# Expert FFN on one core: gate and up with the weight tiles stationary instead of the tokens

## What was changed

Gate and up get the weight tiles (128x128) stationary and the tokens moving. The tokens' high and low parts lie side by side in one tile `xs`, so that one matmul with `wh` moves 192 columns and gives both wh x xh and wh x xl, in two halves of the accumulator; a second matmul, with `wl`, moves the 96 high columns into the first half. The hidden block comes out with hidden units on partitions, so the transposes into `phid` are gone. ScalarE copies one half of the accumulator out, VectorE adds the other; SiLU, the product and the split follow in SBUF. Down's weights are read with rows in another order, in runs of 4 KB instead of 8 KB.

```diff
-    rows = w[0, bass.ds(e, 1), :, :].rearrange("o (p k) n -> p (o k) n", p=P)
+    order = "o (p k) n -> p (o k) n" if j < 4 else "o (k p) n -> p (o k) n"
+    rows = w[0, bass.ds(e, 1), :, :].rearrange(order, p=P)
...
-        xh = [c.sb(ctx, f"{tag}_xh{s}", [P, KD * BLK], F32R) for s in range(2)]
-        xl = [c.sb(ctx, f"{tag}_xl{s}", [P, KD * BLK], F32R) for s in range(2)]
+        xs = [c.sb(ctx, f"{tag}_xs{s}", [P, KD, 2, BLK], F32R) for s in range(2)]
...
-        pg = c.ps(ctx, tag + "_pg", [BLK, BANK])
-        pu = c.ps(ctx, tag + "_pu", [BLK, BANK])
+        pg = c.ps(ctx, tag + "_pg", [P, 2 * BANK])
+        pu = c.ps(ctx, tag + "_pu", [P, 2 * BANK])
...
@@ ScalarE, step @@
                     if shift != CLOSING:
-                        for kind in GATE:
-                            high(N, u, kind + shift)
+                        high(N, u, GATE[0] + shift)
+                    if shift != FIRST:
+                        act.wait_ge(S["unit_used"], used(N - 1, UP[1], shift_of(N - 1) if isinstance(N, int) else INNER))
+                        act.wait_ge(S["h_done"], N)
+                        nc.scalar.activation(by_spot(low_u), sides(pu[:])[1], ACT.Copy).then_inc(S["u_copied"], 1)
+                        act.wait_ge(S["g_summed"], N + 1)
+                        nc.scalar.activation(act_g[:], act_g[:], ACT.Silu).then_inc(S["silu_done"], 1)
+                    if shift != CLOSING:
+                        high(N, u, GATE[1] + shift)
                         x_high(N, u)
...
                     if shift != FIRST:
+                        act.wait_ge(S["h_done"], N + 1)
+                        if not (isinstance(N, int) and N == 1):
+
+                            act.wait_ge(S["unit_used"], used(N - 1, DOWN[1]))
+                        nc.scalar.activation(hh[:], hid[:], ACT.Copy).then_inc(S["h_hi"], 1)
                         for kind in DOWN:
                             high(N, u, kind + shift)
                     if shift != CLOSING:
                         act.wait_ge(S["unit_used"], used(N, GATE[1], shift))
-                        act.wait_ge(S["h_done"], N + 1)
-                        nc.scalar.activation(act_g[:], pg[:], ACT.Silu).then_inc(S["silu_done"], 1)
...
+                        act.wait_ge(S["g_summed"], N + 1)
+                        nc.scalar.activation(by_spot(low_g), sides(pg[:])[1], ACT.Copy).then_inc(S["g_copied"], 1)
@@ VectorE @@
                 def hidden(k):
...
+                    dve.wait_ge(S["u_copied"], k + 1)
+                    dve.wait_ge(S["h_lo"], k + 1)
+                    nc.vector.tensor_tensor(by_spot(hid), sides(pu[:])[0], by_spot(low_u), ALU.add).then_inc(S["u_summed"], 1)
+                    dve.wait_ge(S["u_summed"], k + 2)
+                    dve.wait_ge(S["silu_done"], k + 1)
+                    nc.vector.tensor_tensor(hid[:], hid[:], act_g[:], ALU.mult).then_inc(S["h_done"], 1)
...
+                        low(N, u, GATE[0] + shift)
                     if shift != FIRST:
                         hidden(N - 1)
                     if shift != CLOSING:
+                        low(N, u, GATE[1] + shift)
                         x_low(N, u)
@@ TensorE, into_hidden @@
                         for b in range(4):
                             k = (kind % 2) * 4 + b
-                            n = slice(b * DE, (b + 1) * DE)
-                            mm = three_passes(nc, out[:], xh[u][:, k * BLK:(k + 1) * BLK], xl[u][:, k * BLK:(k + 1) * BLK],
-                                              wh[s][:, n], wl[s][:, n], k == 0, k == KD - 1)
+                            for m in range(MT):
+                                n = slice(b * DE + m * P, b * DE + (m + 1) * P)
+                                nc.tensor.matmul(out[:, spot(m):spot(m) + 2 * BLK], wh[s][:, n],
+                                                 xs[u][:, k, :, :].rearrange("p c n -> p (c n)"), start=k == 0 and m % 2 == 0, stop=False,
+                                                 skip_group_check=True)
+                                mm = nc.tensor.matmul(out[:, spot(m):spot(m) + BLK], wl[s][:, n], xs[u][:, k, 0, :],
+                                                      start=False, stop=k == KD - 1, skip_group_check=True)
                         mm.then_inc(S["unit_used"], 1)
@@ TensorE, step @@
-                        pe.wait_ge(S["silu_done"], N + 1)
+                        pe.wait_ge(S["g_summed"], N + 1)
                         into_hidden(N, u, pg, GATE, shift)
-                    if shift != FIRST:
                         pe.wait_ge(S["h_done"], N + 1)
-                        pe.wait_ge(S["h_lo"], N)
-                        for t in range(DE // P):
-                            mm = nc.tensor.transpose(phid[:, t * BLK:(t + 1) * BLK], hid[:, t * P:(t + 1) * P],
-                                                     c.ident[0:BLK, 0:BLK])
-                        mm.then_inc(S["h_turned"], 1)
-                    if shift != CLOSING:
                         into_hidden(N, u, pu, UP, shift)
```

More of the change, by code:

```diff
@@ L1249, in experts @@
         xg = [c.sb(ctx, f"{tag}_xg{s}", [BLK, D], F32) for s in range(2)]
-        xh = [c.sb(ctx, f"{tag}_xh{s}", [P, KD * BLK], F32R) for s in range(2)]
-        xl = [c.sb(ctx, f"{tag}_xl{s}", [P, KD * BLK], F32R) for s in range(2)]
+        xs = [c.sb(ctx, f"{tag}_xs{s}", [P, KD, 2, BLK], F32R) for s in range(2)]
         ids = [c.sb(ctx, f"{tag}_ids{s}", [BLK, 1], I32) for s in range(2)]
-        act_g = c.sb(ctx, tag + "_act_g", [BLK, DE], F32)
-        hid = c.sb(ctx, tag + "_hid", [BLK, DE], F32)
+        act_g = c.sb(ctx, tag + "_act_g", [P, DE // P * BLK], F32)
+        hid = c.sb(ctx, tag + "_hid", [P, DE // P * BLK], F32)
+        low_g = c.sb(ctx, tag + "_low_g", [P, DE // P * BLK], F32)
+        low_u = c.sb(ctx, tag + "_low_u", [P, DE // P * BLK], F32)
         hh = c.sb(ctx, tag + "_hh", [P, DE // P * BLK], F32R)
@@ L1257, in experts @@
         ys = [c.sb(ctx, f"{tag}_ys{s}", [BLK, D], F32) for s in range(2)]
-        pg = c.ps(ctx, tag + "_pg", [BLK, BANK])
-        pu = c.ps(ctx, tag + "_pu", [BLK, BANK])
+        pg = c.ps(ctx, tag + "_pg", [P, 2 * BANK])
+        pu = c.ps(ctx, tag + "_pu", [P, 2 * BANK])
         px = c.ps(ctx, tag + "_px", [P, D])
-        phid = c.ps(ctx, tag + "_phid", [P, BANK])
         py = c.ps(ctx, tag + "_py", [BLK, D])
         S = {n: c.sem(f"{tag}_{n}") for n in ("w_hi", "w_lo", "unit_used", "x_turned", "x_hi", "x_lo",
-                                              "silu_done", "h_done", "h_turned", "h_hi", "h_lo",
+                                              "g_copied", "g_summed", "silu_done", "u_copied", "u_summed", "h_done", "h_hi", "h_lo",
                                               "y_copied", "ids_ready", "passed")}
@@ L1268, in experts, with part, spot, sides @@
         stored = [c.sem(f"{tag}_stored{s}") for s in range(2)]
-        def tiles4(ap):
-            return ap.rearrange("p (b n) -> p b n", n=4 * BLK)
+        MT = DE // P
+        def part(slot, lo):
+            return xs[slot][:].rearrange("p (b t) c n -> p b t c n", b=2)[:, :, :, lo, :]
         def banks4(ap):
-            return ap.rearrange("p (b n) -> p b n", n=BANK)[:, :, 0:4 * BLK]
+            return ap.rearrange("p (b n) -> p b n", n=BANK)[:, :, 0:4 * BLK].rearrange("p b (t n) -> p b t n", n=BLK)
+        def spot(m):
+            return m // 2 * BANK + m % 2 * (2 * BLK)
+        def sides(ps):
+            both = ps.rearrange("p (b n) -> p b n", n=BANK)[:, :, 0:4 * BLK].rearrange("p b (m c n) -> p b m c n", m=2, c=2)
+            return both[:, :, :, 0, :], both[:, :, :, 1, :]
+        def by_spot(buf):
+            return buf[:].rearrange("p (b m n) -> p b m n", b=2, m=2)
         FIRST, INNER, CLOSING = (2, 0, -4)
@@ L1375, in x_high @@
                     act.wait_ge(S["x_turned"], N + 2)
-                    nc.scalar.activation(tiles4(xh[u][:]), banks4(px[:]), ACT.Copy).then_inc(S["x_hi"], 1)
+                    nc.scalar.activation(part(u, 0), banks4(px[:]), ACT.Copy).then_inc(S["x_hi"], 1)
                 def y_out(i, u, k, down):
@@ L1418, in _ @@
                 dve.sem_inc(S["x_lo"], 1)
+                dve.sem_inc(S["g_summed"], 1)
+                dve.sem_inc(S["u_summed"], 1)
                 dve.sem_inc(S["h_done"], 1)
@@ L1431, in x_low @@
                     dve.wait_ge(S["x_hi"], N + 1)
-                    nc.vector.tensor_tensor(tiles4(xl[u][:]), banks4(px[:]), tiles4(xh[u][:]).bitcast(F32),
-                                            ALU.subtract).then_inc(S["x_lo"], 1)
+                    nc.vector.tensor_tensor(part(u, 1), banks4(px[:]), part(u, 0).bitcast(F32), ALU.subtract).then_inc(S["x_lo"], 1)
                 def hidden(k):
[L1436 to L1441, removed]
+                    dve.wait_ge(S["u_copied"], k + 1)
[4 more added lines that the diff above has]
+                    nc.vector.tensor_tensor(hid[:], hid[:], act_g[:], ALU.mult).then_inc(S["h_done"], 1)
```

(12 more changed lines are left out.)

## The program it belongs to

```python
def expert_block(args):
    xb, e = args
    return (jax.nn.silu(xb @ w_gate[e]) * (xb @ w_up[e])) @ w_down[e]
```

## Baseline

| | |
|---|---|
| time, median of 3 runs | 1424.87 us (1424.72 to 1427.02) |
| profiled execution, its time | 1424.23 us |
| its span | 1422.5 us |
| PE busy, whole span | 1219.2 us (86%) |
| PEld busy | 919.9 us (65%) |
| DVE busy | 875.8 us (62%) |
| ACT busy | 739.7 us (52%) |
| rounding of weights, ACT, 192 times | 1918 ns each |
| low parts of weights, DVE, 192 times | 2289 ns each |
| gate, up and down matmuls, nine groups of 256 | 392 to 409 ns each, overlapping |

### One profiled run, no edit

How to read it: one execution, slowest core, us unless ns; L and a number is a source line. 1 busy time by engine, 2 the same in 40 slices (tenths; PEclk the granted TensorE clock), 3 DMA queues, 4 the chain that set the end, 5 groups by cost and what they waited for, 6 DMA issues and landing times. The chain is left out here.

```text
span 1422.5 us, 18503 instructions
## 1 busy us (share of the span) xinstructions
PE 1219.2 (86%) x6174; PEld 919.9 (65%) x6174; DVE 875.8 (62%) x951; ACT 739.7 (52%) x850; POOL 149.2 (10%) x140
## 2 busy tenths in 40 slices
PE   3799999999999999699824999999999999999700
PEld 2597678768767876488723666666666666666500
DVE  4334534453455345533375888888888888888525
ACT  5234344344334344522205777777777777777422
POOL 0000000000000000010002111111111111111043
PEclk9999999999999999899956999999999999999855
DMA  4121010111011110454345999999999999999256
GB/s 135 32 75 45 17 44 15 44 31 43 12 35 43 29 44 0 167 182 143 111 192 203 362 398 390 397 392 396 396 388 393 397 396 393 390 399 393 109 161 220
DMA packets 80460, 285.04 MB, mean 200 GB/s; under 512 B 12280, under 2 KB 38904, under 8 KB 55856
## 3 DMA queue, kind: packets, MB, share of 16 engines
q1 hardware_dynamic: 68384, 242.09, 45.0%
q0 software_dynamic: 8464, 30.02, 6.9%
q10 hardware_dynamic: 3584, 12.58, 2.2%
HBM read 255.01 MB, written 29.66 MB: 200 GB/s over the span
## 5 line engine op out<-in xcount | busy, mean ns | idle before, releaser
L1428 DVE TENSOR_TENSOR m_wl<-raw,m_wh 128x2048 fp32r<-128x2048 f32 x192 | 437.3, 2289 | 88.5 <-ACT m_wh L1372 86.2
L1372 ACT ACTIVATE m_wh<-raw 128x2048 fp32r<-128x2048 f32 x192 | 367.7, 1918 | 150.5 <-PE m_py L277 50.7
L289 PE MATMUL a_pj<-zh,a_wh 128*128 128x348 f32 (+1 forms) x432 | 112.0, 358 | 0.0
L289 PE MATMUL a_pj<-zl,a_wh 128*128 128x348 f32 (+1 forms) x432 | 111.8, 358 | 0.0
L289 PE MATMUL a_pj<-zh,a_wl 128*128 128x348 f32 (+1 forms) x432 | 110.7, 355 | 0.0
L275 PE MATMUL m_py<-m_wh,m_hh 128*96 128x512 f32 x256 | 103.6, 405 | 8.2 <-DVE m_hl L1457 8.2
L275 PE MATMUL m_pg<-m_wh,m_xh 128*96 128x512 f32 x256 | 104.6, 409 | 5.8 <-DVE m_xl L1432 4.4
L275 PE MATMUL m_pu<-m_wh,m_xh 128*96 128x512 f32 x256 | 102.6, 401 | 0.0
L277 PE MATMUL m_pg<-m_wh,m_xl 128*96 128x512 f32 x256 | 102.1, 399 | 0.0
L276 PE MATMUL m_py<-m_wl,m_hh 128*96 128x512 f32 x256 | 101.9, 398 | 0.0
L276 PE MATMUL m_pg<-m_wl,m_xh 128*96 128x512 f32 x256 | 101.8, 398 | 0.0
(11 more groups left out here) (259 smaller groups left out, 2139.1 us busy)
## 6 DMA issues: line engine op xcount, KB each, us to landing
raw<-in_w_gate_dram SPq DMA_DIRECT2D x64, 1024.0 KB, 8.1
raw<-in_w_up_dram SPq DMA_DIRECT2D x64, 1024.0 KB, 8.7
raw<-in_w_down_dram SPq DMA_DIRECT2D x64, 1024.0 KB, 7.7
a_raw<-in_w_in_dram SPq DMA_DIRECT2D x26, 512.0 KB, 3.8
yrows<-m_ys ACTq DMA_DIRECT2D x32, 384.0 KB, 7.7
yrows<-o_blank POOLq DMA_DIRECT2D x22, 384.0 KB, 4.5
a_cb<-negcum SPq DMA_DIRECT2D x8, 520.0 KB, 3.8
n_x<-in_x_dram SPq DMA_DIRECT2D x8, 512.0 KB, 3.2
```

What stands on the lines that cost most here:

```text
L289: mm = nc.tensor.matmul(out, w[:, k, 0:m], z[:, k, at:at + n], start=n_pass == 0, stop=n_pass == PASSES - 1)
L1372: nc.scalar.activation(wh[s][:], raw[j][:], ACT.Copy).then_inc(S["w_hi"], 1)
L1428: nc.vector.tensor_tensor(wl[s][:], raw[j][:], wh[s][:].bitcast(F32), ALU.subtract).then_inc(S["w_lo"], 1)
```

## Timing with the edit

New time over old: 1.0792, so slower.

The changed kernel takes 1538.08 us, median of 4 runs (1537.12 to 1539.67), against 1424.8 us before: ratio 1.0792, 95% interval 1.0773 to 1.0811, that is 113 us slower. The profiled execution took 1537.87 us, its span is 1536.1 us.

What follows compares the result with a forecast made beforehand. TensorE was taken to bound the expert stage, with weight loads exposed: plus 3.0, less 0.5, plus 0.1 is 2.6 us a step; 32 x 2.6 = 83 us, so 1507 us, range 1450 to 1555.

Steps and rivals of the forecast that it cites:

- The main cause: Gate and up: 128 weight loads of 128 columns don't hide behind few moving columns, 0.11 to 0.12 us each.
- The way by which the prediction saw the change come out faster: Rival: adjacent loads overlap fully, gate and up 9.6 us, step stops near 17.2 us, about 1400 us; faster given 0.15.
- The estimate of one later step: Each expert-stage step grows by 2.6 us: 2.5 from gate, up and transposes, 0.1 from waiting.
- gate and up plus 3.0: Gate and up in one step take 14.0 us instead of 11.0, at 0.11 us a load.
- transposes gone minus 0.5: Four transposes of the hidden block drop out of each step, saving about 0.5 us.
- third term: Before gate, ScalarE's copy and SiLU precede the chain for the tokens' low part: 0.1 us more a step.
- the multiplication by 32: All 32 expert-stage steps were priced alike: 32 x 2.6 = 83 us added.
- upper reading: Weight load in gate and up: upper end of the estimated 0.11 to 0.12 us for 128 columns.
- Transfers and the 4 KB runs: Down's weights, expert stage: 4 KB runs cost nothing at the lower rate of transfer.
- little room lies behind: Expert stage: TensorE sets the pace, but with DMA share 1.01 at 394 GB/s transfers leave little room for a faster step.
- The sums on ACT and DVE fit: Expert stage: the added sums on ACT and DVE fit in the longer step; no time added.

## Looking back

### Why the prediction was right, and where it was too low

**The main cause was forecast and holds.** In gate and up, 128 loads of 128-column weight tiles a step take 0.1116 us each and run back to back: 14.3 us, where 48 matmuls of 512 moving columns and four transposes took 11.5. A later step takes 20.61 us instead of 17.95, and the 30 later ones of the 32 are 81 of the 113 us. With stationary tiles of 112 columns and everything else equal the loads came 0.098 us apart, the step took 18.90 us and the kernel 1480.2 us. With 192 moving columns for each pair of matmuls instead of 288, loads at the high clock still came 0.1115 us apart. The change moves fewer columns in gate and up (288 x 64 = 18,432 instead of 24,576), but that gains nothing: the loads, which had been hidden behind the movement, were now the longer part. The way by which the prediction saw the change come out faster, a pair of matmuls in 0.15 us with loads that overlap, did not come about: a pair took 0.223 us. The Trainium skill, "TensorE: Matmul & The Clock Gate", section "LDWEIGHTS (loading the stationary operand)", gives the columns divided by 1.2 as the time of a load in ns, 107 ns for 128 columns. At the high clock the spacings of the loads agree to about 5 per cent: 111.6 ns for 128 columns, 98 for 112 where the page gives 93. At the low clock the spacing was 214 ns, twice the page's figure. "Perfetto Trace Analysis" of the Trainium skill, section "Identifying the Most-Contended Engine", says that matmul busy time is a bad measure of how much room is left, and to take the useful arithmetic and the busy time of the weight loads instead. The windows agree in this: PE is busy for 299 and 300 of 300 us and tells the two kernels apart not at all, PEld for 209 and 274.

**The estimate of one later step was close: 2.6 us forecast, 2.66 measured.** Its terms were gate and up plus 3.0, transposes gone minus 0.5, a longer chain of waits plus 0.1. The first two together came to 2.80, since the load took 0.1116 us, not 0.11, and the old stretch 11.5 us as 11.0 + 0.5 had it. The third term was wrong in sign for a later step, where the rest of the step went from 6.44 to 6.30 us: the prediction held that ScalarE's copy and SiLU, put ahead of the split of the tokens, would make TensorE wait a little longer for gate. In the later steps it doesn't; the low part ends at 1101.76 and the first load starts at 1101.89, after 0.27 us of idle time in place of 0.45. The likely reason, which no run isolates, is that the product of the hidden block, which had stood between the low part of the weights and that of the tokens on VectorE, moved ahead in the same change. Two slips of the prediction's arithmetic are small: 1424.87 + 83 is 1508 and not 1507, and 192 columns at the rate of 512 in 0.23 us take 86 ns and not 80.

**The step that failed is the multiplication by 32.** The prediction priced every step like a steady one, at the high clock, and had no term for the entry into the stage. The first two steps cost 33.0 us more instead of 5.3. In them gate and up took 27.34 and 27.35 us where they had taken 12.87 and 13.09: 28.7 us. The other 4.2 us are a longer wait for the tokens of block 1.

The larger part is the clock. TensorE comes into the stage at 1.2 GHz, after some 13.3 us of waiting for the first tokens. In the kernel before, the clock was back at 2.4 GHz 3.5 us after the first 512-column matmul. In the kernel after, it stayed at 1.2 GHz through gate and up of two blocks, 27 us each instead of 14, although TensorE was busy for 15.00 of 15.00 us; it rose in the first down. With useless 512-column matmuls in the gaps before block 0 and block 1, and nothing else changed, the clock was high from the first gate on, the two steps took 39.0 us instead of 65.7, and the kernel 1511.06 us. So the low clock on entry costs the changed kernel 27 us. Not all of that is a difference to the kernel before, which ran some matmuls of both blocks at the low clock too: 12.87 us against 48 x 0.23 = 11.0, and 13.09 against 11.5, about 3.4 us by estimate.

The smaller part is the prediction's own third term, in the place where it did count. In block 1 no down lies between the turning of the tokens and gate, and ScalarE's copy and SiLU delay gate: 7.60 us from the first transpose to gate instead of 3.36. The prediction had allowed 0.1 us a step for it. This part is read from the traces; no run changes this order alone.

With the clock set right the kernel came out 4 us from the 1507 forecast, which is closer than the terms were, since the longer wait of 4.2 us and the 3.4 us that the kernel before lost at the low clock nearly cancel. The measured 1538.08 lies in the range given, 1450 to 1555, by its width and not by a thought of the clock: 0.12 us a load, the prediction's upper reading, would have given 1548.

**Transfers and the 4 KB runs were rightly left out of the sum.** With the down weights read in 8 KB runs the kernel took 1537.49 us. But the reason given ("little room lies behind" a DMA share of 1.01) was weak. The share was 1.01 at 394 GB/s, 0.97 at 345 and, with the narrower tiles, 1.01 at 374, and in all three TensorE was busy for over 299 of 300 us, so in none did it wait for a transfer. The prediction's rival, loads fully hidden, would have leaned on that number for a step of no less than 17.2 us; no run here shows where such a floor is.

**The sums on ACT and DVE fit**, as forecast: in 300 us of later steps ACT is busy for 213 us and DVE for 239, less than before, and TensorE is busy for all of them.

### What to carry to other kernels

Before turning a matmul round so that it moves fewer columns, compare each matmul's moving time with the spacing of its weight loads: for float32 tiles of 128 columns that was 0.112 us, more than 192 moving columns take (86 ns, by the 0.23 us of 512), so the weight loads and not the columns set the pace. By the same rate some 250 moving columns for each load would be needed to cover it, an estimate; here they were 144 on average. Price the first steps of a stage on their own, at the clock with which TensorE enters it, and look at the granted clock as well as at busy time. Where a stage starts after a gap, matmuls of no use in the gap can be worth their trouble (here 27 us), but their number must fit: when they ran on for 9 us after the tokens had come and left 3.7 us idle in the next gap, only 6 us were gained. Look also at the chain of waits in the first steps, where the work that hides it later is still missing.

### What was not expected of the hardware

- A TensorE that is busy all the time can stay at 1.2 GHz: two stretches of gate and up of 27 us each, loads 0.214 us apart.
- It can also fall to 1.2 GHz without a gap: with only 96 moving columns for each load, and 300.00 of 300 us busy, the clock fell in every later step (mean 0.65), and the kernel with the smaller work took 1839.03 us instead of 1538.08. The same loads with 288 moving columns a pair kept 1.00 in the later steps once it was granted, but did not win it back at the start of the stage.
- After a wait of 3.69 us before block 1 the clock fell some 1.0 us into the matmuls that followed (from 794.36 to about 795.4 us) and it stayed there until 825 us, through all of gate and up. The kernel before shows the same after a wait of 2.54 us: its clock fell some 1.1 us into gate of block 1, but with 512-column matmuls it was back 3.4 us later.
- The DMA share stayed at 0.96 to 1.01 while the rate of transfer went from 394 to 345 GB/s. Why the queues' engines count as busy at the lower rate was not tried.
